# Windowed attention of a two-block fp32 kernel: values as a weight-stationary tile with transposes, key groups copied by ScalarE and VectorE

## What was changed

The values are computed as a second tile of the same form as the keys, with the bias on the partitions, and lie transposed in `v3`; after the first two query tiles TensorE turns them by four transposes into bank 2, and the split into high and low reads from there. The key groups are written to both halves of the partitions by 64x512 copies on ScalarE and subtractions on VectorE, without matmuls. The two constant loads (`bv3`, `dup3`) are gone, and the row of the final norm's weights comes from an array of its own.

```diff
@@ window_kv
             sp.wait_ge(z_low, KT)
-            sp.dma_start(bv3[:, :], bvc[:, 0:P].to_broadcast([P, P])).then_inc(got_con, 16)
-            sp.dma_start(dup3[:, :, :], con[...]).then_inc(got_con, 16)
             sp.dma_start(dist3f[:, :], con[:, CCOL["dist2"]:CCOL["dist2"] + 256]).then_inc(got_con, 16)
 (tensor)
             tile_of(pe, n0, 0, bank[0][:, :], H).then_inc(tiles, 1)
-            for tt in range(TT):
-                mm = rows_of(pe, n0, tt, bank[1][:, P * tt:P * tt + P], P, c0=P)
-            mm.then_inc(tiles, 1)
-            pe.wait_ge(got_con, CON4)
-            pe.wait_ge(drained, m0 + 1)
-            for g in range(2):
-                pe.matmul(bank[4 + g][:, :], dup3[:, g, :], k3[:, :], start=True, stop=True).then_inc(kd3_mm, 1)
+            tile_of(pe, n0, 1, bank[1][:, :], H).then_inc(tiles, 1)
 (scalar)
-            act.wait_ge(drained, m0 + 2)
-            for g in range(2):
-                act.activation(vhl3[:, :, g, 0:HD], v3[:, :, HD * g:HD * g + HD], ACT.Copy).then_inc(v3_high, 1)
-            for g in range(2):
-                act.wait_ge(kd3_mm, g + 1)
-                act.activation(kdh3[:, g, :], bank[4 + g][:, :], ACT.Copy).then_inc(kd3_done, 1)
+            act.wait_ge(drained, m0 + 1)
+            for g in range(2):
+                for to in range(2):
+                    act.activation(kdh3[HD * to:HD * to + HD, g, :], k3[HD * g:HD * g + HD, :],
+                                   ACT.Copy).then_inc(kd3_high, 1)
 (vector)
             split_lo(dve, n0 + 2)
-            dve.wait_ge(tiles, 2 * n0 + 2)
-            dve.wait_ge(got_con, CON4)
-            dve.tensor_tensor(v3[:, :, :], bank[1][:, :].rearrange("p (t d) -> p t d", t=TT),
-                              bv3[:, :].unsqueeze(1).to_broadcast([P, TT, P]), ALU.add).then_inc(drained, 1)
-            for g in range(2):
-                dve.wait_ge(v3_high, g + 1)
-                dve.tensor_tensor(vhl3[:, :, g, HD:P], v3[:, :, HD * g:HD * g + HD], vhl3[:, :, g, 0:HD].bitcast(F32),
-                                  ALU.subtract).then_inc(v3_low, 1)
             dch(dve, dve.tensor_scalar(nsink[:, :], pcol("sinks", n=NH), -1.0, None, ALU.mult))
             for g in range(2):
-                dve.wait_ge(kd3_done, g + 1)
-                dve.tensor_tensor(kdl3[:, g, :], bank[4 + g][:, :], kdh3[:, g, :].bitcast(F32),
-                                  ALU.subtract).then_inc(kd_low, 1)
+                dve.wait_ge(kd3_high, 2 * g + 2)
+                for to in range(2):
+                    ins = dve.tensor_tensor(kdl3[HD * to:HD * to + HD, g, :], k3[HD * g:HD * g + HD, :],
+                                            kdh3[HD * g:HD * g + HD, g, :].bitcast(F32), ALU.subtract)
+                ins.then_inc(kd_low, 1)
+                if g == 0:
+                    dve.wait_ge(tiles, 2 * n0 + 2)
+                    dve.tensor_scalar(v3[:, :], bank[1][:, :], pcol("b_v"), None, ALU.add).then_inc(drained, 1)
@@ window_attention
 (tensor)
             query_tile(0)
             query_tile(1)
             pe.wait_ge(drained, d0)
+            for tt in range(TT):
+                mm = pe.transpose(bank[2][:, P * tt:P * tt + P], v3[:, P * tt:P * tt + P], ident[:, :])
+            mm.then_inc(v3_turned, 1)
             pe.wait_ge(c4_ready, 1)
             pe.wait_ge(kd_low, 10)
-            pe.wait_ge(v3_low, 2)
             scores(0)
             query_tile(2)
+            pe.wait_ge(v3_low, 1)
             scores(1)
 (scalar)
             queries_high(0)
+            act.wait_ge(v3_turned, 1)
+            act.activation(vhl3[:, :, :, 0:HD], bank[2][:, :].rearrange("p (t g d) -> p t g d", t=TT, g=2),
+                           ACT.Copy).then_inc(v3_high, 1)
             queries_high(1)
             split_hi(act, n0)
 (vector)
             query_out(0)
             query_out(1)
+            dve.wait_ge(v3_high, 1)
+            dve.tensor_tensor(vhl3[:, :, :, HD:P], bank[2][:, :].rearrange("p (t g d) -> p t g d", t=TT, g=2),
+                              vhl3[:, :, :, 0:HD].bitcast(F32), ALU.subtract).then_inc(v3_low, 1)
             split_lo(dve, n0)
```

More of the change, by code:

```diff
@@ L70 @@
           ("norm_a", 8), ("conv_a", 48), ("convb_a", 12), ("dt_bias", 1), ("a_log", 1), ("d_skip", 8),
-          ("ssd_norm", 8), ("lam", 4), ("subln", 1), ("norm_c", 8), ("b_q", 8), ("b_k", 1), ("b_g", 8),
+          ("ssd_norm", 8), ("lam", 4), ("subln", 1), ("norm_c", 8), ("b_q", 8), ("b_k", 1), ("b_v", 1), ("b_g", 8),
           ("sinks", 16), ("final", 8)]
@@ L123, in pack_params @@
         "subln": tiles(a["subln_a_2"]), "norm_c": tiles(a["norm_c_2"]),
-        "b_q": tiles(b_in[:1024]), "b_k": tiles(b_in[1024:1152]), "b_g": tiles(b_in[OFF_G_C:]),
+        "b_q": tiles(b_in[:1024]), "b_k": tiles(b_in[1024:1152]), "b_v": tiles(b_in[1152:1280]), "b_g": tiles(b_in[OFF_G_C:]),
         "sinks": np.tile(a["sinks_c_2"][0][None, :], (P, 1)),
@@ L132 @@
 CONSTS = [("ident", 128), ("ones", 128), ("eps1", 1), ("eps2", 1), ("halves", 2), ("maskc", 4 * NCMP), ("keepc", 4 * NCMP),
-          ("cos", 512), ("sin", 512), ("perm", 128), ("blk", 128), ("dup0", 128), ("dup1", 128),
+          ("cos", 512), ("sin", 512), ("perm", 128), ("blk", 128),
           ("causal", 128), ("rcnt", 4 * 16), ("causal_t", 512), ("sel", SSD_H * 128), ("selp", 8 * 128),
@@ L152, in make_consts @@
         perm[j ^ 32, j] = 1.0
-    dup = []
-    for g in range(2):
[L155 to L158, removed]
     t = np.arange(S).reshape(TT, P).T
@@ L179, in make_consts @@
         "perm": perm, "blk": (i[:, None] // 64 == i[None, :] // 64).astype(f),
-        "dup0": dup[0], "dup1": dup[1],
         "causal": np.where(i[None, :] <= i[:, None], 0.0, NEG),
@@ L195, with two_blocks @@
 TOTAL_ITEMS = 112
-def two_blocks(nc, x, par, con, bvc, w, out):
+def two_blocks(nc, x, par, con, fin, w, out):
     ctx = ExitStack()
@@ L351, in two_blocks @@
     CON_K = 16 * 2
-    CON2, CON3, CON4 = CON_K + 16, CON_K + 16 * 2, CON_K + 16 * 5
+    CON2, CON3, CON4 = CON_K + 16, CON_K + 16 * 2, CON_K + 16 * 3
     got_con = sem("got_con")
@@ L3029, in two_blocks @@
     osum3 = at("osum3", SC_AT + 12 * K, [S])
-    v3 = at("v3", Y + 28 * K, [TT, P])
+    v3 = at("v3", Y + 28 * K, [S])
     pth3 = at("pth3", Y + 58 * K, [2, 7 * P], F32R)
     ptl3 = at("ptl3", SC_AT, [2, 7 * P], F32R)
-    bv3 = at("bv3", Y + 66 * K, [P])
-    dup3 = at("dup3", Y + 67 * K, [2, P])
     k3 = at("k3", Y + 68 * K, [S])
@@ L3047, in two_blocks @@
     wrow = at("wrow", SC_AT + 14 * K, [D])
-    kd3_mm, kd3_done, o3_half, c4_ready = (
-        sem(n_) for n_ in ("kd3_mm", "kd3_done", "o3_half", "c4_ready"))
+    v3_turned, kd3_high, o3_half, c4_ready = (
+        sem(n_) for n_ in ("v3_turned", "kd3_high", "o3_half", "c4_ready"))
     dg3_done, o3_out = sem("dg3_done"), sem("o3_out")
@@ L3058, in _ @@
             sp.wait_ge(z_low, KT)
-            sp.dma_start(bv3[:, :], bvc[:, 0:P].to_broadcast([P, P])).then_inc(got_con, 16)
-            sp.dma_start(dup3[:, :, :], con[:, CCOL["dup0"]:CCOL["dup0"] + 256].rearrange(
-                "p (g n) -> p g n", g=2)).then_inc(got_con, 16)
             sp.dma_start(dist3f[:, :], con[:, CCOL["dist2"]:CCOL["dist2"] + 256]).then_inc(got_con, 16)
@@ L3125, in _ @@
             sp.wait_ge(c4_ready, 1)
-            sp.dma_start(wrow[:, :], bvc[:, P:P + D].to_broadcast([P, D])).then_inc(got_con, 16)
+            sp.dma_start(wrow[:, :], fin.to_broadcast([P, D])).then_inc(got_con, 16)
             with sp.Fori(0, 2) as i:
@@ L3595 @@
     arrays = {"x": np.asarray(inputs["x"])[0], "par": pack_params(inputs), "con": make_consts(),
-              "bvc": np.concatenate([np.asarray(inputs["b_in_c_2"])[0, OFF_KV_C + P:OFF_G_C],
-                                     np.asarray(inputs["final_norm_2"]).reshape(-1)])[None, :]}
+              "fin": np.asarray(inputs["final_norm_2"]).reshape(1, -1)}
     for name in WEIGHTS:
```

## What the kernel has to compute

```python
def odd_layer(h, w_in, b_in, sinks, w_out):
    proj = h @ w_in + b_in                       # 1024 q, 128 k, 128 v, 1024 gate columns
    q, k, v, g = jnp.split(proj, ODD_SPLITS, axis=-1)
    q = q.reshape(b, s, 16, 64); k = k.reshape(b, s, 2, 64); v = v.reshape(b, s, 2, 64)
    o = sliding_window_attention(q, k, v, sinks, alibi_slopes(16))   # window 128
    return (o * jax.nn.silu(g)) @ w_out
# second_block ends with rmsnorm(x, final_norm)
```

## Baseline

| | us |
|---|---|
| median of 3 runs | 1661.05 (1656.33 to 1662.28) |
| the profiled execution, its own time | 1660.67 |
| its span | 1658.7 |
| TensorE matmuls busy | 1588.6 (96%) |
| VectorE busy | 1026.3 (62%) |
| ScalarE busy | 832.0 (50%) |
| chain that ended last, TensorE's share | 76% |
| mean granted TensorE clock | 0.983 |

### One profiled run, no edit

The page is one execution under the profiler, slowest core; times in us unless marked ns, Lnnn a source line. Parts: engine busy times, 40 slices in busy tenths (PEclk is TensorE's granted clock), DMA queues, the critical chain, the costliest instruction groups (busy, mean ns, idle before and its releaser), DMA issues.

```text
span 1658.7 us, 23535 instructions
## 1 busy us (share of the span) xinstructions
PE 1588.6 (96%) x8720; PEld 1356.9 (82%) x8720; DVE 1026.3 (62%) x1785; ACT 832.0 (50%) x1598; POOL 94.6 (6%) x159
## 2 busy tenths in 40 slices
PE   7998999999999999999999999999999999999988
PEld 6987787887778888888888889778877888888877
DVE  6567987886555655656234433897666456648873
ACT  6646566665433555554123222786462563337763
POOL 1321400001000000000000000000000000000000
PEclk9999999999999999999999999999999998999999
DMA  7531112122442233332232233011123112131011
GB/s 217 147 91 45 39 51 70 48 74 88 167 128 81 72 101 101 101 89 95 95 107 84 78 106 98 31 52 53 53 77 100 53 52 76 60 115 52 26 51 52
DMA packets 149160, 135.87 MB, mean 82 GB/s; under 512 B 9016, under 2 KB 143160, under 8 KB 149064
## 3 DMA queue, kind: packets, MB, share of 16 engines
q1 hardware_dynamic: 143944, 120.30, 23.8%
q0 software_dynamic: 4544, 13.67, 2.6%
q10 hardware_dynamic: 576, 0.60, 0.1%
HBM read 124.33 MB, written 7.34 MB: 79 GB/s over the span
## 4 chain that ended last, share of the span: by engine, by line
PE 76%; DVE 12%; ACT 6%; issue 5%; DMA 1%; POOL 0%; DVEq 0%; SPq 0%; ACTq 0%
PE bank L304 21%; PE bank L306 20%; PE bank L305 20%; PE bank L1258 2%; PE bank L1244 2%; PE bank L1221 1%; ACT whi L282 1%; DVE pr L1409 1%; PE bank L2827 1%; DVE ptl L1414 1%; DVE wlo L289 1%; PE bank L2120 1%; ACT pr L3244 1%; DVE nm L1397 1%; PE bank L2147 1%
## 5 line engine op out<-in xcount | busy, mean ns | idle before, releaser
L304 PE MATMUL bank<-hh,whi 128*128 128x512 f32 (+1 forms) x1192 | 459.4, 385 | 16.4 <-DVE wlo L289 7.1
L306 PE MATMUL bank<-hh,wlo 128*128 128x512 f32 (+1 forms) x1192 | 449.1, 377 | 0.0
L305 PE MATMUL bank<-hl,whi 128*128 128x512 f32 (+1 forms) x1192 | 448.0, 376 | 0.0
L282 ACT ACTIVATE whi<-wraw 128x2048 fp32r<-128x2048 f32 x111 | 212.4, 1914 | 281.8 <-PE bank L306 264.7
L289 DVE TENSOR_TENSOR wlo<-wraw,whi 128x2048 fp32r<-128x2048 f32 x100 | 229.0, 2290 | 157.1 <-ACT whi L282 156.4
L304 PEld LDWEIGHTS bank<-hh,whi 128*128 128x128 f32 x1192 | 228.6, 192 | 57.5 <-issue 6.1
L306 PEld LDWEIGHTS bank<-hh,wlo 128*128 128x128 f32 x1192 | 228.2, 191 | 41.0
L305 PEld LDWEIGHTS bank<-hl,whi 128*128 128x128 f32 x1192 | 229.1, 192 | 36.2 <-issue 0.2
L304 PE MATMUL bank<-ah,whi 128*128 128x512 f32 (+1 forms) x240 | 88.7, 370 | 3.5 <-issue 1.9
L1302 ACT ACTIVATE pr<-bank,nm 128x128 f32<-128x128 f32 (+3 forms) x128 | 66.6, 532 | 42.4 <-DVE nm L1397 42.4
L1414 DVE TENSOR_TENSOR ptl<-bank,pth 128x128 fp32r<-128x128 f32 (+3 forms) x128 | 56.7, 485 | 49.0 <-ACT pth L1320 48.6
(11 more groups left out here) (428 smaller groups left out, 3101.0 us busy)
## 6 DMA issues: line engine op xcount, KB each, us to landing
wraw<-in_w_in_a_dram SPq DMA_DIRECT2D x52, 512.0 KB
wraw<-in_w_up_dram SPq DMA_DIRECT2D x42, 512.0 KB
wraw<-in_w_in_dram SPq DMA_DIRECT2D x34, 512.0 KB, 7.8
wraw<-in_w_in_c_dram SPq DMA_DIRECT2D x18, 512.0 KB
wraw<-in_w_down_dram SPq DMA_DIRECT2D x16, 512.0 KB
wraw<-in_w_out_a_dram SPq DMA_DIRECT2D x16, 512.0 KB
aside<-stage POOLq DMA_DIRECT2D x20, 256.0 KB, 2.3
wraw<-in_w_attn_br_dram SPq DMA_DIRECT2D x8, 512.0 KB
```

The source lines that it names most:

```text
L282: act.activation(whi[:, p], wraw[:, p], ACT.Copy).then_inc(w_hi_done, 1)
L304: pe.matmul(out, ws[0], hs[0], start=first, stop=False)
L305: pe.matmul(out, ws[0], hs[1], start=False, stop=False)
L306: return pe.matmul(out, ws[1], hs[0], start=False, stop=last)
```

## A guess before measuring

TensorE, running without a gap, was taken as the bound, its cost being the distance between matmul starts. The terms 5.2 + 1.8 - 0.4 gave 6.6 us less, for 1654.5 us, between 1650.5 and 1658.5.

## On the chip

The edit hardly moved the run time (-0.42%).

The changed kernel takes 1651.89 us (median of 14 runs, 1650.04 to 1656.16) against 1657.74 us for the kernel before (14 runs, 1655.94 to 1663.86). The ratio is 0.9958 with a 95% interval of 0.9947 to 0.9969, or 7.0 us less (1657.74 x 0.0042), between 5.1 and 8.8; the two medians by themselves lie 5.85 us apart.

The account below looks back on a forecast made before the run.

Parts of the forecast that it names:

- The values: Making of the values: 96 matmuls of 128 columns (10.67 us) become a tile of 24 (5.44 us), 5.2 us less.
- four transposes: Turning the values on TensorE after the first two query tiles: about 0.4 us more.
- The keys: Copying of the key groups through fp32 matmuls on TensorE goes away: 1.8 us less.
- The copies on ScalarE and the subtractions on VectorE: Half-tile key copies, 0.63 us each on ScalarE, lie under 10.9 us of query tiles, done some 2 us before the scores.
- The delay of the first head's softmax: ScalarE's values copy and query copies delay head 0 by about 2 us; query tiles 2 and 3 should cover it.
- All of the gain on the path: The whole 6.6 us saving shortens the kernel, as TensorE bounds the attention behind.
- The forecast level: Whole time of the changed kernel: 1654.5 us, between 1650.5 and 1658.5.
- The saving itself: Whole kernel: 6.6 us less, from the values, the key copying and the added transposes.
- The forecast's way to a slower kernel: Softmax delay makes TensorE wait about 2.5 us at first probability transposes; about 1667 us; slower by over 0.5%: 0.04.
- its clock term: After that TensorE wait, a mean granted clock of 0.977 in place of 0.983 adds about 10 us.

## Afterwards

### Why the prediction held

The cause of the gain is that TensorE, which runs without a gap in this part of the kernel, gets less to do: 24 matmuls of 512 columns for the values in place of 96 of 128, and no fp32 matmuls that copy the keys. The stretch from the first matmul of the key tile to the first of the scores went from 28.90 to 22.24 us, 6.66 us less; made alone, the first part of the change takes off 4.89 us and the second 1.67. The whole time fell by 7.0 us (5.1 to 8.8).

- **The values, forecast as 5.2 us less, and 0.4 more for four transposes.** The value tile took 5.43 us where the rows took 10.67, and the transposes took 0.36 us: 4.9 us net. With this part alone on the kernel before, the stretch was 4.89 us shorter and the ratio 0.9961. A reason can be read from the kernel before, where every matmul has a weight load (PEld) ahead of it. Among the 128-column matmuls the loads are busy all the time, 10.67 of 10.67 us for 96 of them, and with 512 columns only 4.59 of 5.57 us.

```profile
1453.90:1459.47 5.57, 5.57 (x24) 4.59 (x25) 2.29 (x1) 1.08 (x1) 0.00 (x0) 1.00 0.45 157
1459.47:1470.14 10.67, 10.67 (x98) 10.67 (x96) 0.75 (x1) 0.00 (x0) 0.00 (x0) 1.00 0.01 2
```

  These are windows of that kernel: length, then busy us and count of PE, PEld, DVE, ACT and POOL, the granted clock, DMA share and GB/s. The busy share alone doesn't show a limit, as the profile records each load as 0.19 us long at either width, so that loads 0.11 us apart overlap in it:

```profile
1457.21 0.19 PEld L304 LDWEIGHTS bank<-hh,whi 128*128 128x128 f32 x1
1457.43 0.19 PEld L305 LDWEIGHTS bank<-hl,whi 128*128 128x128 f32 x1
...
1460.03 0.19 PEld L304 LDWEIGHTS bank<-whi,hh 128*128 128x128 f32 x1
1460.14 0.19 PEld L305 LDWEIGHTS bank<-wlo,hh 128*128 128x128 f32 x1
```

  The distances between starts say more. A matmul of 128 columns takes 0.111 us from start to start. In the same trace, the half tiles just before, of 256 columns, start every 0.12 us, hardly slower for twice the columns:

```profile
1449.09 0.28 PE L306 MATMUL bank<-hh,wlo 128*128 128x256 f32 x1
1449.21 0.28 PE L304 MATMUL bank<-hh,whi 128*128 128x256 f32 x1
```

  The Trainium skill, "TensorE: Matmul & The Clock Gate", section "LDWEIGHTS (loading the stationary operand)", gives a weight load in ns as its columns divided by 1.2, an estimate of 107 ns for 128 columns. The trace's distance of 0.111 us is near it; the recorded length of a load, 0.19 us, is not. So that the load sets the pace at 128 columns is argued from these rows and not shown; it was not varied by itself. What is shown is the price: 0.111 us a matmul, 96 times, against 0.227 us, 24 times.
- **The keys, forecast as 1.8 us less.** With the key copies alone moved off TensorE, the stretch was 1.67 us shorter. The whole time (ratio 0.9989, interval 0.9973 to 1.0005) is too coarse to show it by itself. The copies on ScalarE and the subtractions on VectorE, forecast to be done some 2 us before the scores, were: in the changed kernel the keys' subtractions end at 1471.18 us, 3.0 us ahead of the first scores at 1474.22. The split of the queries behind them, the last thing that these scores need of VectorE, ends at 1472.60, 1.6 us ahead.

```profile
1469.79 1.39 DVE L3079 TENSOR_TENSOR kdl<-k,kdh 64x512 fp32r<-64x512 f32 x2
1471.21 1.39 DVE L3299 TENSOR_TENSOR qs<-q,qs 64x512 fp32r<-64x512 f32 x2
```

- **The delay of the first head's softmax, forecast as about 2 us and covered "with little to spare".** It is 1.9 us: the first exponential of head 0 starts 7.87 us after the first scores where it was 6.00. It was covered. VectorE's idle time before the eviction of query tile 3, which TensorE waits for, went from 3.12 to 1.69 us. With 10.59 us of further copies on ScalarE at this place, TensorE waited 8.84 us longer (one run), so about 1.75 us of slack is what there was.
- **All of the gain on the path.** From the first scores to the end of the execution it is 175.90 us before and 175.88 after. Nothing was given back. The constants and loads play no part: with them put back, the stretch stays at 22.24 us and the ratio is 0.995 (0.9927 to 0.9972).
- **What was off.** The forecast level, 1654.5 us, is 2.6 us over the measured 1651.89, because it started from 1661.05, a median of three runs; over 14 runs the same kernel has 1657.74. The saving itself, 6.6 us, was forecast well. The forecast's way to a slower kernel, the softmax delay reaching TensorE, did not come about, and its clock term was too high: it put 10 us on a lower granted clock after a wait of 2.5 us. With the copies added on ScalarE, even after a wait of 9.78 us the clock was 0.5 for 12 matmuls, which cost 2.4 us. The wait was also on the eviction of query tile 3, not at the first transposes of the probabilities as forecast.

The 1.92 us by which the changed trace leads already at the key tile lie in stages that the change doesn't touch. The key tile began at 1453.90 us in the kernel before and at 1451.98 in the changed one; with the values alone changed it was 1452.03, with the keys alone 1450.31, with the constants and loads put back 1451.69, and with the copies added on ScalarE 1452.56. The kernel with the keys alone changed keeps the constants and loads of before and still leads by 3.6 us, so these don't make the lead. Two things differ in the traces. TensorE is idle for 1.10 us at one place in the kernel before, with nothing in the profile that it waited for ("issue"), and in none of the other five:

```profile
479.82 0.47 PE L304 MATMUL bank<-mh,whi 128*128 128x512 f32 x1 [1.10 <-issue]
```

Up to 1450 us the granted clock was also at its lower level for longer: an estimate from the mean clock of each 10 us gives 44.4 us before, 37.4 after, and 37.4 to 40.8 in the others. Whether this is chance of a single execution or comes with the change was not tried.

### What to carry to other kernels

Where TensorE has no gaps, count the distance between matmul starts: with a weight load of 128 columns ahead of each, one with 128 moving columns costs here almost as much as one with 256 (0.111 and 0.120 us) and half of one with 512 (0.227), so making the tile in the weight-stationary form and turning it afterwards (5.43 + 0.36 us) beats making it by rows (10.67 us). Put the turned tile's evictions where the other engines have slack, and read that slack as the idle time of the engine just before the instruction that TensorE waits for. For a change of 0.1 to 0.4%, compare a stretch between two fixed instructions in two traces; parts of 4.89 and 1.67 us could be told apart there when the whole times could hardly show the second.

### What the runs showed of the hardware

- In the changed kernel with 16 further copies on ScalarE, the granted clock went from its upper level (1.0, 2.4 GHz) to the lower (0.5, 1.2 GHz) while TensorE had nothing to do for 9.78 us. It was still at 0.5 for the next 5.3 us, in which 12 matmuls of 512 columns started every 0.427 us in place of 0.227, and it went back to the upper level in the part behind (mean 0.96). This wait cost 2.4 us on top of itself. The Trainium skill, "TensorE: Matmul & The Clock Gate", section "What's actually happening", names the same two levels; the trace agrees.
- With fp32r operands, matmuls of 512 columns start every 0.227 us in a full row of them. The Trainium skill, "TensorE: Matmul & The Clock Gate", section "Back-to-back issue gap", states about 131 ns for 512 columns and 81 ns for 128 in a stream with weight loads; this case measured 227 and 111 ns, and the measurement decides. The Trainium skill's formula there for an isolated matmul at the upper clock, N/2.4 + 2.5 ns, gives 216 ns for 512 columns, which is nearer.
- Copies of 64x512 into the other half of the partitions cost ScalarE about as much as those within a half: four in a row in the changed kernel, two within a half and two across, took 2.58 us, and four in a row in the kernel before, all within their half, took 2.56.
